# Rotary half-swap copied by ScalarE, sin product and pooled values on GpSimd

## The edit

ScalarE copies the two halves of a QK chunk, swapped, from PSUM into one of two buffers; GpSimd multiplies that buffer in place by a sine table whose sign is laid out for it; VectorE keeps the cosine product (now behind the copies, since it gives the bank back) and the sum. The pooled value moves from VectorE to GpSimd, at the end of the PU step: the token is scaled by the window in place, then subtracted from the running sum into the free running-sum buffer; the factor 1/window goes into the channel scale that PW applies. PW reads that buffer, so the next chunk's running sums wait for PW. The first strip's 16 edge tokens move along.

```diff
@@ -140,7 +140,6 @@
             yield ("pf" if (s == 0 and c == 1) else None)
         yield
         chunk("PU", s, 0)
-        pl.add("PF", s, 0)
         yield
 
     def pz(s, g):
@@ -149,7 +148,6 @@
 
     def b(s):
         pend = False
-        pfin = None
         chunk("Z", s, 0)
         pz(s, 0)
         yield
@@ -159,9 +157,6 @@
                 chunk("Z", s, t)
             if pend:
                 chunk("FT", s, t - 1)
-            if pfin is not None:
-                pl.add("PF", s, pfin)
-                pfin = None
             yield
             pl.give(pl.two("S", s, t, 1))
             if t > 0:
@@ -170,7 +165,6 @@
             pv = pl.two("PV", s, t, 0)
             if t < 3:
                 chunk("PU", s, t + 1)
-                pfin = t + 1
             yield
             pl.add("PV1", s, t)
             pl.add("FD", s, t)
@@ -306,7 +300,7 @@
         xs = [sb(f"xs{i}", [128, D], BF16) for i in range(2)]
         hT = [sb(f"hT{i}", [128, 8, W], BF16) for i in range(2)]
         qf = sb("qkf", [128, W], F32)
-        tf = sb("t2", [128, W], F32)
+        tf = [sb(f"t2{i}", [128, W], F32) for i in range(2)]
         cs = sb("cs", [128, W], F32)
         sn = sb("sn", [128, W], F32)
         qT = sb("qT", [128, 4, W], BF16)
@@ -321,7 +315,6 @@
         pB = sb("pB", [128, 16 + W], F32)
         csh, snh = pA[:, 0:128], pB[:, 0:128]
         hist = sb("hist", [128, 4, 16], F32)
-        pooled = sb("pooled", [128, W], F32)
         spz = sb("spz", [128, W], F32)
         gpT = [sb(f"gpT{i}", [128, 4, W], BF16) for i in range(2)]
         sg0 = sb("sg0", [128, W], F32)
@@ -402,7 +395,7 @@
                 e.dma_start(out=xa[0][:, :], in_=x_h[:, :]).then_inc(sem("x0"), 16)
                 e.dma_start(out=cst[:, :], in_=cst_d[:, :]).then_inc(sem("cst"), 16)
                 e.dma_start(out=qf[:, 0:128], in_=id_d[:, :]).then_inc(sem("id"), 16)
-                e.dma_start(out=tf[:, 0:512], in_=msk_d[:, :]).then_inc(sem("msk"), 16)
+                e.dma_start(out=tf[0][:, :], in_=msk_d[:, :]).then_inc(sem("msk"), 16)
                 e.dma_start(out=csh, in_=cos_d[:, 0:128]).then_inc(sem("csh"), 16)
                 e.dma_start(out=snh, in_=sin_d[:, 0:128]).then_inc(sem("snh"), 16)
                 for st in pl.steps:
@@ -456,6 +449,7 @@
 
                 adds = 0
                 npu = 0
+                edge = 0
                 e.memset(vA[:, :, :, :], 1.0).then_inc(sem("pool_ones"), 1)
                 wcols(C_K, 256, "kv")
                 wload(pw, pw_d[:, :, :], "pw")
@@ -487,8 +481,8 @@
                         npu += 2
                         e.wait_ge(sem("pool_hist"), npu - 1)
                         e.tensor_copy(out=hist[:, g, :], in_=pu[:, W:W + 16]).then_inc(sem("pool_hist"), 1)
-                        if npu > 2:
-                            e.wait_ge(sem("dve_pooled"), nth[("PF", s, g)] - 1)
+                        if nth[st] > 1:
+                            e.wait_ge(sem("dve_gp"), nth[st] - 1)
                         else:
                             e.wait_ge(sem("dve_rope"), nth[("QK", HALO, 4)])
                         e.tensor_tensor(out=pA[:, 1:n], in0=pu[:, 1:n], in1=pu[:, 0:n - 1],
@@ -502,6 +496,35 @@
                                             op=ALU.add).then_inc(sem("pool_add"), 1)
                             adds += 1
                             a, b_, sh, lo = b_, a, sh * 2, lo2
+
+                        e.wait_ge(sem("pool_hist"), npu)
+                        e.wait_ge(sem("pool_add"), adds)
+                        e.tensor_scalar(out=pu[:, 16:16 + W], in0=pu[:, 16:16 + W], scalar1=float(2 << g), scalar2=None,
+                                        op0=ALU.mult).then_inc(sem("pool_puw"), 1)
+                        e.wait_ge(sem("pool_puw"), nth[st])
+                        op = e.tensor_tensor(out=b_[:, 16:16 + W], in0=a[:, 16:16 + W], in1=pu[:, 16:16 + W], op=ALU.subtract)
+                        if s > 0:
+                            op.then_inc(sem("pool_pooled"), 1)
+                        else:
+                            op.then_inc(sem("pool_edge"), 1)
+                            ic = cst[:, CS_INVC + g * 16:CS_INVC + (g + 1) * 16]
+                            e.tensor_tensor(out=b_[:, 0:16], in0=a[:, 16:32], in1=ic,
+                                            op=ALU.mult).then_inc(sem("pool_edge"), 1)
+                            edge += 2
+                            e.wait_ge(sem("pool_edge"), edge)
+                            e.tensor_tensor(out=b_[:, 16:32], in0=b_[:, 0:16], in1=pu[:, 16:32],
+                                            op=ALU.subtract).then_inc(sem("pool_pooled"), 1)
+                    elif k == "QK":
+                        n = 128 if s == HALO else W
+                        i = nth[st] % 2
+                        s_ = snh if s == HALO else sn
+                        if s == HALO:
+                            e.wait_ge(sem("snh"), 16)
+                        elif st[2] == 4:
+                            e.wait_ge(sem("sn"), 16 * (s + 1))
+                        e.wait_ge(sem("act_swap"), 2 * nth[st])
+                        e.tensor_tensor(out=tf[i][:, 0:n], in0=tf[i][:, 0:n], in1=s_[:, 0:n],
+                                        op=ALU.mult).then_inc(sem("pool_sin"), 1)
                     elif k == "BA":
                         e.wait_ge(sem("dve_bp"), nth[st])
                         e.wait_ge(sem("dve_ba"), nth[st])
@@ -727,10 +750,21 @@
                         e.wait_ge(sem("pe_fa"), nth[st])
                         e.activation(out=w_in[:, st[2], C_PU:C_PU + 512], in_=bank(bankof[st]),
                                      func=AF.Copy).then_inc(sem("act_fold"), 1)
+                    elif k == "QK":
+                        n = 128 if s == HALO else W
+                        i = nth[st] % 2
+                        e.wait_ge(sem("pe_qk"), nth[st])
+                        if nth[st] > 2:
+                            e.wait_ge(sem("dve_rope"), nth[st] - 2)
+                        else:
+                            e.wait_ge(sem("dve_id"), 2)
+                        src = bank(bankof[st], n)
+                        e.activation(out=tf[i][0:64, 0:n], in_=src[64:128, :], func=AF.Copy).then_inc(sem("act_swap"), 1)
+                        e.activation(out=tf[i][64:128, 0:n], in_=src[0:64, :], func=AF.Copy).then_inc(sem("act_swap"), 1)
                     elif k == "PU":
                         e.wait_ge(sem("pe_pu"), nth[st])
                         if nth[st] > 1:
-                            e.wait_ge(sem("dve_pooled"), nth[st] - 1)
+                            e.wait_ge(sem("pool_pooled"), nth[st] - 1)
                         e.activation(out=pu[:, 16:16 + W], in_=bank(bankof[st]), func=AF.Copy).then_inc(sem("act_pu"), 1)
                     elif k == "PZ":
                         e.wait_ge(sem("pe_pz"), nth[st])
@@ -792,10 +826,11 @@
                 e.wait_ge(sem("id"), 16)
                 e.tensor_copy(out=idb[:, :], in_=qf[:, 0:128]).then_inc(sem("dve_id"), 1)
                 e.wait_ge(sem("msk"), 16)
-                e.tensor_copy(out=msk[:, :], in_=tf[:, 0:512]).then_inc(sem("dve_id"), 1)
+                e.tensor_copy(out=msk[:, :], in_=tf[0][:, :]).then_inc(sem("dve_id"), 1)
                 e.wait_ge(sem("cst"), 16)
-                e.tensor_scalar(out=psc[:, :], in0=cst[:, CS_PSC:CS_PSC + 4], scalar1=0.5, scalar2=None,
-                                op0=ALU.mult).then_inc(sem("dve_psc"), 1)
+                for g in range(4):
+                    e.tensor_scalar(out=psc[:, g:g + 1], in0=cst[:, CS_PSC + g:CS_PSC + g + 1], scalar1=0.5 / (2 << g),
+                                    scalar2=None, op0=ALU.mult).then_inc(sem("dve_psc"), 1)
                 e.wait_ge(sem("act_esink"), 1)
                 gain_b = cst[:, CS_GAIN:CS_GAIN + 8].unsqueeze(2).to_broadcast([128, 8, 128])
                 for st in pl.steps:
@@ -812,32 +847,27 @@
                                         op=ALU.mult).then_inc(sem("dve_hT"), 1)
                     elif k == "QK":
                         n = 128 if s == HALO else W
-                        c_, s_ = (csh, snh) if s == HALO else (cs, sn)
+                        i = nth[st] % 2
+                        c_ = csh if s == HALO else cs
                         if s == HALO:
                             e.wait_ge(sem("csh"), 16)
-                            e.wait_ge(sem("snh"), 16)
                         elif st[2] == 4:
                             e.wait_ge(sem("cs"), 16 * (s + 1))
-                            e.wait_ge(sem("sn"), 16 * (s + 1))
-                        e.wait_ge(sem("pe_qk"), nth[st])
+                        e.wait_ge(sem("act_swap"), 2 * nth[st])
                         if nth[st] > 1:
                             e.wait_ge(sem("dve_rope"), nth[st] - 1)
                         else:
                             e.wait_ge(sem("dve_id"), 2)
                             e.wait_ge(sem("dve_zero"), 2)
```

(41 more changed lines are left out.)

## The computation

```python
h = rms_norm(x, norm_gain)
pool_u, pool_z, q, k, v, attn_z, gate_logits = split(h @ w_in)
# pooling: trailing mean over 2, 4, 8, 16 tokens (one window per group of 128 channels), minus the token
pooled = einsum('bsgc,gcd->bsgd', mean_w(pool_u) - pool_u, pool_w) * pool_scale
pool_branch = (pooled * silu(pool_z)) @ w_branch_pool
# rotary positions, halves of each 64-channel head
def apply_rope(t, cos, sin):
    t1, t2 = split(t, 2)
    return concatenate([t1 * cos - t2 * sin, t2 * cos + t1 * sin])
q, k = apply_rope(q), apply_rope(k)
o = sliding_window_gqa_with_sinks(q, k, v, sinks)   # window 128
attn_branch = (o * silu(attn_z)) @ w_branch_attn
g0, g1 = split(sigmoid(gate_logits))
x = x + (g0 * pool_branch + g1 * attn_branch) @ w_out
out = rms_norm(x, final_gain)
```

## Baseline

| | |
|---|---|
| time, median of 3 runs | 468.66 us (467.84 to 469.25) |
| time of the profiled execution | 467.54 us |
| span of its slowest core (the eight: 460.9 to 465.7) | 465.7 us |
| PE (TensorE) busy | 395.4 us, 85% |
| DVE (VectorE) busy | 276.4 us, 59% |
| ACT (ScalarE) busy | 168.2 us, 36% |
| POOL (GpSimd) busy | 132.6 us, 28% |
| granted TensorE clock, mean by core | 0.973 to 0.989 |
| share of the chain that ended last | PE 66%, DVE 17%, issue 7%, DMA 4%, ACT 2%, POOL 2% |

### Its profile

The page is one execution under the profiler, slowest core; times in us unless marked ns, Lnnn a source line. Parts: engine busy times, 40 slices in busy tenths (PEclk is TensorE's granted clock), DMA queues, the critical chain, the costliest instruction groups (busy, mean ns, idle before and its releaser), DMA issues.

```text
span 465.7 us, 7214 instructions; the slowest of 8 cores (460.9 to 465.7 us)
## 1 busy us (share of the span) xinstructions
PE 395.4 (85%) x2296; PEld 191.8 (41%) x2296; DVE 276.4 (59%) x395; ACT 168.2 (36%) x268; POOL 132.6 (28%) x186
## 2 busy tenths in 40 slices
PE   0047759787999999995999999996999998899994
PEld 0035335343444444541444445442444444344441
DVE  2145987868676563699576744698354436632245
ACT  3164434440456423512365424321341414322222
POOL 6110432340235513201224522112325160122212
PEclk9999988998999999999999999999999999999998
DMA  8999789999105000313204000317000000360004
GB/s 162 236 196 255 110 124 215 171 166 181 49 2 182 0 1 0 121 63 129 98 0 182 0 1 1 137 77 238 2 1 1 2 2 0 135 227 0 1 0 180
DMA packets 18259, 42.50 MB, mean 91 GB/s; under 512 B 1328, under 2 KB 5936, under 8 KB 18224
## 3 DMA queue, kind: packets, MB, share of 16 engines
q0 software_dynamic: 9008, 13.24, 19.0%
q1 hardware_dynamic: 9216, 28.82, 17.9%
HBM read 46.90 MB, written 8.39 MB: 119 GB/s over the span
## 4 chain that ended last, share of the span: by engine, by line
PE 66%; DVE 17%; issue 7%; DMA 4%; ACT 2%; POOL 2%; DVEq 1%; POOLq 0%; ACTq 0%; SPq 0%
PE ps L547 35%; PE ps L680 8%; PE ps L648 6%; PE ps L659 6%; PE ps L559 5%; DMA sb_xa<-x_c 3%; PE ps L608 3%; DVE sb_qkf L833 2%; DVE sb_t L831 2%; DVE sb_t L829 2%; DVE sb_kZ L847 2%; PE ps L624 1%; PE ps L572 1%; ACT sb_xs L717 1%; DVE sb_sz L918 1%
## 5 line engine op out<-in xcount | busy, mean ns | idle before, releaser
L547 PE MATMUL ps<-sb_hT,sb_w_in 128*128 128x512 bf16 (+1 forms) x968 | 216.9, 375 | 10.6 <-DVE sb_qkf L833 9.6
L547 PEld LDWEIGHTS ps<-sb_hT,sb_w_in 128*128 128x128 bf16 x968 | 91.4, 98 | 116.8 <-issue 17.7
L510 POOL TENSOR_TENSOR sb_mT<-sb_sg 128x512 bf16<-128x512 f32 x32 | 42.5, 1329 | 149.0 <-DVE sb_sg L932 149.0
L680 PE MATMUL ps<-sb_w_out,sb_mT 128*128 128x512 bf16 x256 | 58.7, 379 | 1.5 <-DVE sb_xa L948 1.5
L928 DVE SCALAR_TENSOR_TENSOR sb_sg<-sb_sg,ps 128x512 f32<-128x512 f32 x32 | 21.9, 684 | 49.5 <-PE ps L648 49.5
L559 PE MATMUL ps<-sb_w_in,sb_hT 128*128 128x128 bf16 (+1 forms) x264 | 41.0, 302 | 7.0 <-DVE sb_qkf L833 3.7
L762 ACT ACTIVATE sb_sg<-ps 128x512 f32<-128x512 f32 x32 | 19.1, 596 | 76.7 <-POOL sb_mT L510 65.3
L902 DVE TENSOR_TENSOR sb_PT<-sb_PT,sb_msk 128x1024 bf16<-128x1024 bf16 x32 | 26.8, 837 | 32.7 <-ACT sb_PT L748 32.7
L748 ACT ACTIVATE sb_PT<-ps 128x1024 bf16<-128x1024 f32 x32 | 32.7, 1020 | 16.9 <-PE ps L608 16.7
L572 PE MATMUL ps<-sb_idb,sb_xs 128*128 128x128 bf16 x136 | 12.4, 245 | 30.0 <-ACT sb_xs L717 28.7
L810 DVE TENSOR_TENSOR sb_hT<-ps,sb_cst 128x1024 bf16<-128x1024 bf16 x17 | 20.6, 1220 | 28.6 <-PE ps L572 28.6
(11 more groups left out here) (87 smaller groups left out, 444.5 us busy)
## 6 DMA issues: line engine op xcount, KB each, us to landing
sb_xa<-x_c SPq DMA_DIRECT2D x20, 512.0 KB, 7.0
sb_ro<-x_c SPq DMA_DIRECT2D x12, 512.0 KB, 6.3
sb_w_in<-w_in_l POOLq DMA_DIRECT2D x2, 2048.0 KB, 41.5
out_c<-sb_ro SPq DMA_DIRECT2D x8, 512.0 KB, 2.7
out_c<-sb_xa SPq DMA_DIRECT2D x7, 512.0 KB, 2.9
sb_w_in<-w_in_l POOLq DMA_DIRECT2D x3, 1024.0 KB, 45.3
sb_w_out<-w_out_l POOLq DMA_DIRECT2D x1, 2048.0 KB, 57.6
sb_w_out<-w_puT_l POOLq DMA_DIRECT2D x1, 1024.0 KB, 25.1
```

The source lines that it names most:

```text
L510: e.tensor_tensor(out=mT[:, st[2], :], in0=sg0[:, :], in1=sg1[:, :], op=ALU.add).then_inc(sem("pool_m"), 1)
L547: mm = e.matmul(bank(bankof[st], n), lhsT=w_in[:, kc, c0:c0 + 128], rhs=hT[s % 2][:, kc, 0:n], start=(kc == 0), stop=(kc == 7))
L680: mm = e.matmul(bank(y + h), lhsT=mT[:, kc, t * 128:(t + 1) * 128], rhs=w_out[:, kc, h * 512:(h + 1) * 512], start=(kc == 0), stop=(kc == 7))
```

## Expected

TensorE was taken to set the time over most of the span, VectorE's chain where the next strip's q and k are made beside the output projection. 468.66 - 11 + 3 gave 461 us, range 455.5 to 468.0.

## Timing with the edit

Slower: a run takes 1.4% more time than it did.

The changed kernel takes 475.72 us (median of 4 runs, 474.48 to 476.51) against 468.96 us for the kernel before (4 runs, 467.84 to 470.49): a ratio of 1.014, 95% interval 1.0101 to 1.0178, slower by about 6.8 us. The profiled execution took 476.29 us; its spans by core are 470.2 to 474.7 us (before: 460.9 to 465.7).

The account below looks back on a forecast made before the run.

Parts of the forecast that it names:

- a gain of 11 us by the rotary part: Two strips with q and k beside an output projection win about 4.5 us each, the first two strips 1 us each.
- a loss of 3 us by the pooled values: GpSimd's pooling step grows by two passes of about 1.2 us; merge additions, ScalarE's gate and PW wait: 3 us off.
- the strongest way to the other side: Longer pooling steps delay ScalarE in most of twelve pooling-merge meetings, 1.3 us each: 478 us worst, 470 likelier; slower 0.12.
- run ahead, one chunk about every 1.4 us: With two buffers, ScalarE's copies and GpSimd's product take about 1.4 us a chunk, under TensorE's 1.74 us.
- 4.5 each: Gain in us claimed for each of two strips whose q and k run beside an output projection.
- 1 us was to be won: Gain claimed for each of the first two strips, 1 us.
- TensorE's waits for the cosine product, 13.3 us: TensorE's waits for the product that frees the bank, over the whole kernel: 9.6 + 3.7 = 13.3 us.

## Afterwards

### Why the prediction was wrong

The forecast was 461 us, 455.5 to 468.0, from a gain of 11 us by the rotary part and a loss of 3 us by the pooled values. The kernel took 475.72 us beside 468.96 us. Measured apart, the rotary part gained about 1 us, and the pooled values on top of it cost 7.9 us.

**The main cause: GpSimd's pooling step became about 3 us longer, and a merge addition that ScalarE's next gate waits for stands behind it.** The scaling pass takes 1.66 us and the subtraction 1.27 to 1.37 us. ScalarE's wait for the merge addition grew from 65.3 to 75.9 us, its longest from 4.4 to 7.2 us; the attention's exponentials stand behind that gate, and each later strip lost 1.7 to 2.0 us. Two runs show that it is this. With the same two passes moved behind the merge addition that is due, all else as changed, the kernel took 470.09 us, 1.0017 of the kernel before instead of 1.014, the wait was 65.7 us again and the later strips' losses were gone. With the scaling pass left out it took 467.93 us, 0.9968.

**The step that put this at 3 us was mis-sized.** The mechanism was named, also as the strongest way to the other side, with 470 us as its likelier time. With the pooled values on GpSimd and the rotary products left on VectorE the kernel took 472.39 us, 3.5 us more than the kernel before beside it, so the term was near for the pooled values by themselves. In the company of the rotary part it is more: 467.84 us with the rotary part alone against 475.72 us with both, some 7.9 us. Most of the extra 4 us lies in the first strip, where no merge runs beside the pooling. As the median of the cores that strip falls back 6.5 us with both, 2.5 us with the rotary part alone, 1.2 us with the pooled values alone, and 2.5 us with both but without the scaling pass; moving the passes behind the merge addition left it at 6.6 us. So there the one pass more costs the extra, and not the order. Read from the trace: with both, ScalarE and GpSimd are late with the copies and sin products, the first pooling step follows them on GpSimd, and VectorE's next transposed tile stands behind the pooled value. From the timelines of VectorE and TensorE after the change:

```profile
70.36 0.75 DVE L901 SCALAR_TENSOR_TENSOR sb_gpT<-sb_pB,sb_psc,sb_spz 128x512 bf16<-128x512 f32 x1 [2.38 <-POOL sb_pB L515]
71.03 1.22 DVE L845 TENSOR_TENSOR sb_hT<-ps,sb_cst 128x1024 bf16<-128x1024 bf16 x1
...
72.49 1.01 PE L582 MATMUL ps<-sb_w_in,sb_hT 128*128 128x128 bf16 x8 [4.53 <-DVE sb_hT L845]
```

TensorE waits 4.5 us for that tile, against 3.3 us in the kernel before and 2.9 us without the scaling pass. How the rest of the first strip's loss splits was not separated. Two passes were taken as 1.2 us each, from the additions; the scaling is dearer, though it has one input.

**The step that gave a gain of 11 us failed.** It took VectorE's 6.8 us of sin products a strip as time that comes back, since with two buffers the copies and products "run ahead, one chunk about every 1.4 us". With the rotary part alone the kernel took 467.84 us beside 468.93 us, a gain of about 1 us in the medians and none outside the interval (0.9972 to 1.001). Its two stretches beside the output projection gained 2.3 and 1.0 us, not 4.5 each, and the first strip lost 2.5 us where 1 us was to be won.

**Why the relay does not run ahead** is read from the trace and was not tried by itself. Beside the output projection every engine takes its steps in the plan's order. With the rotary part alone, the copy for the first q chunk starts on ScalarE at 308.69 us, behind a square of the output stage; that square waited 5.53 us for VectorE's residual, the residual stood behind the sums of k, and these behind GpSimd's product. In the timeline of ScalarE of that run:

```profile
307.52 1.06 ACT L805 ACTIVATE sb_sg<-sb_xa 128x1024 bf16<-128x1024 f32 x1 [5.53 <-DVE sb_xa L965]
308.48 0.19 ACT L805 ACTIVATION_READ_ACCUMULATOR sb_sg<-sb_xa 128x1 f32 x1
308.69 0.59 ACT L749 ACTIVATE sb_t<-ps 64x512 f32<-64x512 f32 x1
...
309.93 0.59 ACT L749 ACTIVATE sb_t<-ps 64x512 f32<-64x512 f32 x1
...
314.32 1.06 ACT L805 ACTIVATE sb_sg<-sb_xa 128x1024 bf16<-128x1024 f32 x1 [3.18 <-DVE sb_xa L965]
...
315.49 0.59 ACT L749 ACTIVATE sb_t<-ps 64x512 f32<-64x512 f32 x1
```

The second buffer was used: ScalarE copied the first two q chunks in a row, at 308.69 and 309.93 us. But the third stood behind the next square, and that again behind a residual that followed the first chunk's sum on VectorE. So the three engines went round in a ring, two chunks at a time: 6.8 us from the first copy to the third, or 3.4 us a chunk in place of 1.4. The kernel before shows that ScalarE's squares wait for VectorE's residual (29.6 us in all), which the prediction did not put in.

**In the first strip the free time of ScalarE was taken twice.** While the q chunks are made there ScalarE also does four squares and two scaled copies for the second strip, some 6.4 us in a row, and the twelve half copies of that strip and the halo come on top. TensorE waited 5.35 us for a bank. With that work put behind the q chunks this wait was 0.8 us, and the time stayed, 475.53 us: the waits for the rows and the tile behind it grew from 4.5 to 9.6 us.

**What was right**: before the change the chain in the stretch beside the output projection did run on VectorE, and with the change both such stretches got shorter, by 2.2 and 1.0 us. That TensorE's waits for the cosine product, 13.3 us, bound what could be won was argued and not shown: they are 13.1 us after the change.

### What to carry to other kernels

Work moved to an engine with idle time is priced by what stands behind it in that engine's order, at the moment it runs: two passes of 3 us here held up an addition of 1.3 us and, through it, the attention of the next tile, and the same passes behind that addition cost the later strips next to nothing. A chain cut into pieces on three engines may not run ahead where a piece stands in an in-order list behind something that waits for the chain itself, as the trace reads here; look for that ring before counting on a second buffer. And a gain is better estimated from the waits of the bounding engine (13.3 us here), less what the relay adds, than from the work that is removed (27 us): about 1 us came back.

### What the runs showed of the hardware

GpSimd's scaling of 128x512 float32 by a constant took 1.66 us in the mean (single ones 1.49 to 1.76), longer than its additions and subtractions of two such inputs, whose groups had means of 1.06 to 1.37 us. The Trainium skill, GPSIMD Engine Reference, section 4.1 "Engine selection", has operations with one input at about line rate and those with two inputs at about half of it; the runs here show the opposite order, and the measurement decides.

VectorE's sum of cosine and sin product, which reads two inputs from SBUF, took 0.75 us in the mean before the change and 1.06 us after it, with single ones after it from 0.69 to 1.61 us; the instruction is the same, and the long ones lie beside a product on GpSimd. Those products took 1.26 to 2.30 us. The Trainium skill, SBUF — State Buffer, section "Who interferes with whom", says that a VectorE instruction with two SBUF inputs contends with a GpSimd instruction that reads SBUF, and that the later one blocks; the trace agrees in kind. It is not what made the kernel slower: the sums were as long (1.05 us) with the rotary part alone, which took 467.84 us.

After TensorE's 5.35 us wait in the first strip its next eight matmuls of 512 columns took 3.57 us, against 1.89 us elsewhere; the granted clock from 59 to 76 us was 0.63 of full speed (of 2.4 GHz, with 1.2 GHz as the lower level), against 0.80 in the kernel before. So the work behind that wait ran slower as well. In the kernel before, the matmuls behind the 3.3 us wait of this strip did too, 1.01 us for eight of 128 columns against 0.61 us elsewhere.
